# Which engine makes the weight remainders of the last stages: GpSimd's share moved to VectorE

**Trace summary.** The page is one execution under the profiler, slowest core; times in us unless marked ns, Lnnn a source line. Parts: engine busy times, 40 slices in busy tenths (PEclk is TensorE's granted clock), DMA queues, the critical chain, the costliest instruction groups (busy, mean ns, idle before and its releaser), DMA issues.

```text
span 318.6 us, 4048 instructions; the slowest of 8 cores (313.6 to 318.6 us)
## 1 busy us (share of the span) xinstructions
PE 279.0 (88%) x1433; PEld 231.1 (73%) x1433; DVE 238.4 (75%) x276; ACT 182.6 (57%) x289; POOL 179.1 (56%) x99
## 2 busy tenths in 40 slices
PE   2898699999789889999889899959997999999591
PEld 2887599999568756778668776648876877768570
DVE  1899999111943197776578759998999999999914
ACT  4888232033004545748576777968866776677422
POOL 0769996155400668664890054549793978967300
PEclk9999599999979799999999999999999999999778
DMA  6994106699999899422049999959999999980001
GB/s 137 313 242 138 48 20 188 125 287 249 284 264 278 230 310 304 135 66 68 2 132 253 275 330 331 358 183 298 296 314 342 315 314 337 321 328 27 0 0 67
DMA packets 26036, 67.77 MB, mean 213 GB/s; under 512 B 4511, under 2 KB 7711, under 8 KB 26016
## 3 DMA queue, kind: packets, MB, share of 16 engines
q1 hardware_dynamic: 25728, 67.25, 70.5%
q10 hardware_dynamic: 288, 0.27, 0.2%
HBM read 60.94 MB, written 0.52 MB: 193 GB/s over the span
## 4 chain that ended last, share of the span: by engine, by line
DVE 28%; PE 25%; DMA 14%; POOL 11%; issue 9%; ACT 7%; SPq 6%; POOLq 0%; DVEq 0%; ACTq 0%
DVE rlo L1385 18%; PE psum L964 5%; PE psum L966 5%; PE psum L965 5%; DMA ksel<-khl 4%; POOL rstd L607 4%; DMA raw<-w_cc 3%; SPq L498 3%; DMA raw<-w 2%; PE psum L1066 2%; DMA raw<-w_s 2%; PE psum L1148 2%; ACT rhi L697 2%; SPq L487 1%; DVE rstd L1411 1%
## 5 line engine op out<-in xcount | busy, mean ns | idle before, releaser
L593 POOL TENSOR_TENSOR rlo<-raw,rhi 128x1024 fp32r<-128x1024 f32 (+1 forms) x49 | 130.2, 2672 | 93.5 <-ACT rhi L697 84.1
L697 ACT ACTIVATE rhi<-raw 128x1024 fp32r<-128x1024 f32 (+1 forms) x83 | 86.2, 1053 | 43.5 <-PE psum L966 27.6
L1385 DVE TENSOR_TENSOR rlo<-raw,rhi 128x1024 fp32r<-128x1024 f32 x42 | 96.8, 2351 | 1.1 <-ACT rhi L697 1.1
L964 PE MATMUL psum<-rhi,vhi 128*128 128x512 f32 (+1 forms) x96 | 37.6, 392 | 6.4 <-DVE rlo L1385 6.1
L966 PE MATMUL psum<-rhi,vlo 128*128 128x512 f32 (+1 forms) x96 | 35.8, 373 | 0.0
L965 PE MATMUL psum<-rlo,vhi 128*128 128x512 f32 (+1 forms) x96 | 35.8, 373 | 0.0
L964 PEld LDWEIGHTS psum<-rhi,vhi 128*128 128x128 f32 x96 | 18.1, 188 | 14.1 <-DVE rlo L1385 9.8
L825 ACT ACTIVATE probs<-probs,nmax 128x1024 f32<-128x1024 f32 (+2 forms) x24 | 18.4, 768 | 11.5 <-DVE nmax L1557 11.5
L964 PE MATMUL psum<-xBhi,wshi 128*128 128x320 f32 x64 | 21.2, 331 | 4.2 <-DVE xBlo L1405 4.1
L1641 DVE TENSOR_TENSOR ptlo<-psum,pthi 128x512 fp32r<-128x512 f32 (+1 forms) x28 | 18.3, 685 | 6.4 <-ACT pthi L860 5.5
L964 PE MATMUL psum<-rhi,hhi 128*128 128x512 f32 x44 | 18.6, 424 | 4.9 <-issue 3.4
(11 more groups left out here) (233 smaller groups left out, 644.2 us busy)
## 6 DMA issues: line engine op xcount, KB each, us to landing
raw<-w_gate SPq DMA_DIRECT2D x22, 512.0 KB, 13.8
raw<-w_up SPq DMA_DIRECT2D x22, 512.0 KB, 13.5
raw<-w_d SPq DMA_DIRECT2D x22, 512.0 KB, 12.4
raw<-w SPq DMA_DIRECT2D x8, 512.0 KB, 8.7
raw<-w_o SPq DMA_DIRECT2D x8, 512.0 KB, 3.7
raw<-x_b SPq DMA_DIRECT2D x8, 320.0 KB, 5.3
raw<-w_s SPq DMA_DIRECT2D x8, 256.0 KB, 6.5
raw<-w_q SPq DMA_DIRECT2D x4, 512.0 KB, 8.9
```

Of the source, the lines that this page charges most:

```text
L593: pool.tensor_tensor(dst, raw_of(p, n), as_f32(hi), ALU.subtract).then_inc(lo_pool, 1)
L697: act.activation(dst, raw_of(p, n), ACT.Copy).then_inc(w_hi, 1)
L964: pe.matmul(out, s_hi, m_hi_, start=start, stop=False)
L1385: dve.tensor_tensor(dst, raw_of(p, n), as_f32(hi), ALU.subtract).then_inc(lo_dve, 1)
```

**Starting point.**

| what | before |
|---|---|
| time, median of 3 runs | 319.27 us (318.94 to 320.17) |
| time of the profiled execution (its span) | 318.6 us on the slowest core; 313.6 to 318.6 us over the eight |
| TensorE busy (matmuls) | 279.0 us, 88% |
| VectorE busy | 238.4 us, 75% |
| ScalarE busy | 182.6 us, 57% |
| GpSimd busy | 179.1 us, 56% |
| share of VectorE's remainders (line 1385) in the chain that ended last | 18% |
| first remainder on VectorE, 128x512, at 5.6 us | 692 ns; GpSimd is busy 0 tenths of that fortieth of the span |
| granted TensorE clock, 220 to 280 us, and 300 to 319 us | 1.00, and 0.77 |
| last matmul of the chain starts at | 310.87 us |

**Task.**

```python
    mixed = jnp.concatenate([_rmsnorm(conv_out, gn_conv_g[l]), _rmsnorm(nsa_out, gn_nsa_g[l])], axis=-1)
    h = h + mixed @ w_out[l]

    u2 = _rmsnorm(h, norm2_g[l])
    h = h + (jax.nn.silu(u2 @ w_gate[l]) * (u2 @ w_up[l])) @ w_down[l]
return _rmsnorm(h, norm_f_g)
```

**Modification.**

`lo_on_vector` says for each piece which engine makes its remainder. Before, VectorE made three of five from piece `LATE` on, 42 of the 70, and GpSimd the other 28. Now VectorE makes all 70. The counts that the other engines wait for follow from the same function, and nothing else differs.

```diff
 def lo_on_vector(p):

-    return p == ("ws", 0) or p[0] == "r" and p[1] >= LATE and p[1] % 5 in (0, 2, 4)
+    return p == ("ws", 0) or p[0] == "r" and p[1] >= LATE


 LO_POOL = {p: i + 1 for i, p in enumerate([p for p in HI_ORDER if not lo_on_vector(p)])}
```

**Effect.** The edit saved 4.9% of the run time.

| what | before | after |
|---|---|---|
| time, median | 319.27 us | 305.54 us (4 runs) |
| ratio after / before | | 0.9509, 95% interval 0.9452 to 0.9566 |
| span of the profiled execution, slowest core | 318.6 us | 304.5 us |
| spans of the eight cores | 313.6 to 318.6 us | 298.0 to 304.5 us |
| TensorE, VectorE, GpSimd busy | 279.0, 238.4, 179.1 us | 276.8, 217.5, 97.7 us |

What follows compares the result with a forecast made beforehand. VectorE was taken as the limit from about 205 to 300 us, TensorE's work after the change. Idle time of 7.5 us plus 2.6 us from slow matmuls gave 10.1: 319.3 - 10.1 = 309.2 us, range 304.5 to 314.5 us.

Steps and rivals of the forecast that it cites:

- The cause: From 205 to 300 us, VectorE and GpSimd hold each other up; with GpSimd silent every remainder costs about 1.21 us.
- the transfers or ScalarE: Rival: these lengthen the remainders; 24 more at 2.45 us add 59 us, kernel 378 us; slower by over 0.5% given 0.04.
- VectorE stops being the limit: From 200 to 300 us, VectorE's work falls from 98.1 to 82.4 us, and TensorE's own work becomes the limit.
- TensorE's regained idle time: Between 200 and 300 us, 7.5 of TensorE's 10.8 us idle come back; some of it is the start and turns.
- The pause near 297 us and the slow matmuls: Without TensorE's pause near 297 to 300 us, 13 matmuls from 300.5 us stand 0.23 us apart, not 0.43, giving 2.6 us.
- The start of the stretch: VectorE makes up to five more remainders in order before its small steps, roughly paid by shorter ones.

**Why the prediction was right in kind and short in size.**

**The cause: right.** The prediction read VectorE's long subtractions (2351 ns in the mean, 1209 at the shortest) as VectorE and GpSimd holding each other up, and named the transfers or ScalarE as the rival. The main cause of the 15.7 us is this contention: GpSimd's subtractions stretched those of VectorE, the full engine for which TensorE waited. After the change all 70 remainders on VectorE took 1206 to 1228 ns, with the transfers as dense as before (a DMA share of 0.99 to 1.00 from 220 to 260 us in both). With VectorE making all of them and GpSimd doing the same 28 subtractions for nobody, the mean went to 1810 ns and the kernel to 341.89 us; with GpSimd filling memory for 55.5 us instead, which reads nothing, it stayed at 1220 ns and 304.24 us. So GpSimd's subtractions are shown to be the cause, whoever needs what they make. That it is their reads is what the second of these two kernels points to, though its fills are also shorter (991 ns). That both engines read through one shared interface is argued, and it is what the Trainium skill states: on the page "SBUF — State Buffer", section "Who interferes with whom", a VectorE instruction with two SBUF inputs contends with a GpSimd instruction that reads SBUF and not with one that only writes it. The two runs agree with it.

The trace of the kernel before had two more signs that I did not use. At one place GpSimd was idle from 242.3 to 246.3 us. VectorE's timeline there and just behind (start, length, what, how many):

```profile
245.01 2.34 DVE L1385 TENSOR_TENSOR rlo<-raw,rhi 128x1024 fp32r<-128x1024 f32 x2
...
251.29 13.95 DVE L1385 TENSOR_TENSOR rlo<-raw,rhi 128x1024 fp32r<-128x1024 f32 x5
```

and GpSimd's timeline of the same kernel:

```profile
239.87 2.40 POOL L593 TENSOR_TENSOR rlo<-raw,rhi 128x1024 fp32r<-128x1024 f32 x1 [0.96 <-ACT rhi L697]
246.28 13.38 POOL L593 TENSOR_TENSOR rlo<-raw,rhi 128x1024 fp32r<-128x1024 f32 x4 [4.01 <-ACT rhi L697]
```

Two remainders in 2.34 us with GpSimd mostly idle, five in 13.95 us while it worked but for 1.7 us. And VectorE's gated product, whose tensors are one in PSUM and one in SBUF, took a median of 738 ns before and 744 after: of those compared, only instructions with two SBUF inputs were stretched.

**VectorE stops being the limit: right.** The prediction gave it 60 remainders at 1.21 us in place of 36 at 2.45. Each took 1.22 us, and TensorE, which before waited 6.1 us for VectorE's remainders by the table of waits, waited for none. The sum set 36 remainders (88.3 us), which are those from 205 us on, against VectorE's 98.1 us from 200 us on, where there are 37 (90.1 us); that moves its 82.4 us by half a microsecond and changes nothing.

**TensorE's regained idle time: the step that was too small.** The prediction took back 7.5 of 10.8 us of idle time, and kept the rest for the start and the turns between blocks. Windows over the stretch from VectorE's last step that splits the mixed activations (`mlo`, at 193.5 us before and 194.4 us after) to the last matmul, before and then after, on core 3, with TensorE's busy time and count first:

```profile
193.50:312.00 118.50, 106.97 (x476) 83.87 (x475) 108.12 (x74) 81.74 (x97) 76.47 (x26) 0.97 0.75 246
```

```profile
194.40:297.00 102.60, 100.71 (x476) 82.74 (x475) 93.29 (x102) 81.16 (x98) 0.00 (x0) 1.00 0.85 278
```

The same 476 matmuls are recorded in both. Idle time fell from 118.50 - 106.97 = 11.5 us to 102.60 - 100.71 = 1.9 us: 9.6 us came back in place of 7.5. The turns between blocks cost nothing once remainders are ready: nearly all that is left lies ahead of 207 us. And busy time fell by 6.3 us, of which the prediction had only the 2.6 us of the slow matmuls. The other 3.7 us had no term in it. Most of them stand in how busy time is counted around a pause, as TensorE's timeline of the kernel before shows:

```profile
275.52 0.39 PE L965 MATMUL psum<-rlo,vhi 128*128 128x512 f32 x1
275.75 0.39 PE L966 MATMUL psum<-rhi,vlo 128*128 128x512 f32 x1
276.46 0.50 PE L964 MATMUL psum<-rhi,vhi 128*128 128x512 f32 x1 [0.32 <-DVE rlo L1385]
276.80 0.40 PE L965 MATMUL psum<-rlo,vhi 128*128 128x512 f32 x1
```

Matmuls are pipelined: in full flow one starts every 0.23 us, but each record is 0.39 us long. The record says 0.32 us idle. By the starts, the matmul at 276.46 came 0.71 us after the one before it, 0.48 more than in full flow, and the next came 0.34 us later, 0.11 too many. The pause cost 0.59 us where its idle time says 0.32. Added up in this way over the stretch on core 3, the 15 pauses of before hide about 3.5 us and the four of after about 1.1. That is 2.4 of the missing 3.7 us; where the other 1.3 lie stays open.

**The pause near 297 us and the slow matmuls: right, 2.6 us and a part of the idle time.** The prediction took 2.6 us back for 13 matmuls at half pace behind a pause; by their starts they cost 2.7. Before the change TensorE was busy 1.6 of the 5 us from 296 to 301 us, and then worked at a granted clock of 0.50, the lower of its two levels (1.2 and 2.4 GHz), from 301 to 306 us, a matmul every 0.43 us. With the old split for all but the last ten pieces, whose remainders VectorE made alone, both were gone, and the stretch from the last `mlo` step to the first step behind the last matmul was 5.4 us shorter between the medians of the eight cores. The whole change shortened it by 15.4 us, so about a third of the gain lay at this one place.

**The start of the stretch: right that it comes out even.** The prediction set up to five more remainders ahead of VectorE's small steps against their being shorter, and put the sum at nothing. VectorE now makes two (2.35 us) where it made one, at four places, and the first gate matmul comes 8.0 us behind the last `mlo` step on core 3 (194.4 to 202.4 us) in place of 6.9 (193.5 to 200.4). But the two small sums just before, which took 1.40 and 2.17 us beside GpSimd, took 0.42 us each, and from the first `mlo` step to the last it is 14.7 us in place of 15.6, which gives about the same back.

So the mechanism was right and the sum was short. The step that failed is the term for TensorE's idle time: put down at 7.5 us, it was worth 9.6 us as idle time and about 13 with the 3.7 us of busy time that fell along with it and had no term.

**What to carry to other kernels.**

When one instruction has a shortest time of 1.2 us and a median of 2.8, the engine isn't slow but held up: look at what the short ones had beside them. An elementwise helper on GpSimd that reads SBUF is not free for a full VectorE whose instructions have two SBUF inputs: here each GpSimd subtraction (2.4 us where nothing held it up) cost VectorE 1.5 to 1.8 us in the mean, more than the 1.22 us for which VectorE would have done the piece itself. And when idle time of TensorE is to come back, count it from the starts of its matmuls, not from the busy time of pipelined records.

**What the runs showed of the hardware.**

- VectorE's subtraction of 128x1024 with both inputs in SBUF takes 1206 to 1228 ns undisturbed. The Trainium skill, page "VectorE: DVE Perf Modes", section "⚠️ The TRN2 errata — SBUF-src ops pay a fixed extra latency per instruction", gives (N + 151) / 0.96 ns for an fp32 addition of two tensors; an estimate by it for N = 1024 is 1224 ns, and the trace agrees.
- The hold-up is mutual: GpSimd's own 128x1024 subtractions took 2706 ns in the mean before the change and 2396 ns among the 20 left after it.
- By single records the one that comes second waits for nearly the whole of the other. With 14 pieces on GpSimd, on core 3, GpSimd subtracted from 203.87 to 206.27 us, and VectorE's remainder, begun at 203.99, ended at 207.35 us: 3.36 us in place of 1.21. Where VectorE's remainder had begun first (282.88 to 284.09 us) it took 1.21 us, and GpSimd's, begun at 283.33, took 3.02 us in place of 2.40. The Trainium skill, page "SBUF — State Buffer", section "SBUF: two separate sides", says that whichever of the two starts first has the shared ports for its whole instruction and the other fully blocks: these records agree.
- On average VectorE loses less than GpSimd's 2.4 us, 1.5 to 1.8 us for each subtraction. Some of GpSimd's time falls beside a remainder that had begun first, as above, or beside VectorE's instructions that are not held up (a gated product from 262.28 to 263.02 us beside a GpSimd subtraction from 262.44 us).
- The lower clock can move. In the kernel with the old split but for the last ten pieces, core 3 had none of it near its end and 0.51 from 211 to 217 us instead, behind pauses of TensorE in the five us before (3.1 busy of 5). The kernel before had similar pauses there at 1.00. Four cores (3, 4, 6 and 7) show such a piece between 205 and 217 us, and their last stretch took 113.4 to 113.8 us; the other four, at 1.00 there, took 112.4 to 112.5. So on these four cores about 1.1 us of what came back at the end was lost again at the start.
